# RWKV-7 heads: the steps of neighbouring head pairs interleaved in each engine's order, and the outputs of chunks as products of their own

**Trace summary.** How to read it: one execution, slowest core, us unless ns; L and a number is a source line. 1 busy time by engine, 2 the same in 40 slices (tenths; PEclk the granted TensorE clock), 3 DMA queues, 4 the chain that set the end, 5 groups by cost and what they waited for, 6 DMA issues and landing times. The chain is left out here.

```text
span 3859.0 us, 58757 instructions
## 1 busy us (share of the span) xinstructions
PE 3590.3 (93%) x23227; PEld 2970.6 (77%) x23227; DVE 2494.1 (65%) x4099; ACT 1541.6 (40%) x2185; POOL 1765.1 (46%) x945
## 2 busy tenths in 40 slices
PE   6999998999999999999999788888799999989998
PEld 4777776778999999978888466666678875767887
DVE  5687785778999888689998754565356405533221
ACT  3555554324333455433333333545232224533222
POOL 5333332335877555688887232111244432324443
PEclk9999998999999999999999898888899999989999
DMA  4333324864887588999999253000146422112232
GB/s 179 107 101 97 113 97 147 269 202 138 303 272 252 199 298 293 313 370 365 371 368 333 86 185 106 3 3 14 45 164 215 154 90 83 66 49 90 97 97 89
DMA packets 244654, 658.04 MB, mean 171 GB/s; under 512 B 25368, under 2 KB 109976, under 8 KB 238528
## 3 DMA queue, kind: packets, MB, share of 16 engines
q1 hardware_dynamic: 204096, 495.42, 37.9%
q0 software_dynamic: 36864, 134.23, 9.7%
q10 hardware_dynamic: 3456, 25.17, 1.9%
HBM read 591.73 MB, written 63.01 MB: 170 GB/s over the span
## 5 line engine op out<-in xcount | busy, mean ns | idle before, releaser
L2491 POOL TENSOR_TENSOR ff_wl<-wf,ff_wh 128x1024 fp32r<-128x1024 f32 x132 | 308.9, 2340 | 430.1 <-ACT ff_wh L2565 430.1
L1909 POOL TENSOR_TENSOR peer_wl<-wf,peer_wh 128x1024 fp32r<-128x1024 f32 x182 | 442.7, 2433 | 101.5 <-ACT peer_wh L1927 99.5
L2060 PE MATMUL peer_y<-peer_xh,peer_wh 128*128 128x384 f32 (+1 forms) x1152 | 401.4, 348 | 14.5 <-DVE peer_xl L2170 7.4
L2061 PE MATMUL peer_y<-peer_xl,peer_wh 128*128 128x384 f32 (+1 forms) x1152 | 394.5, 342 | 0.0
L2062 PE MATMUL peer_y<-peer_xh,peer_wl 128*128 128x384 f32 (+1 forms) x1152 | 394.2, 342 | 0.0
L660 POOL TENSOR_TENSOR br_wl<-wf,br_wh 128x1024 fp32r<-128x1024 f32 x80 | 199.4, 2493 | 375.0 <-ACT br_wh L868 375.0
L2565 ACT ACTIVATE ff_wh<-wf 128x1024 fp32r<-128x1024 f32 x132 | 136.3, 1034 | 506.7 <-PE ff_acc L2527 336.9
L2115 PE MATMUL peer_y<-peer_wh,peer_twh 128*128 128x512 f32 x768 | 299.9, 391 | 4.6 <-DVE peer_twl L2362 4.5
L2117 PE MATMUL peer_y<-peer_wl,peer_twh 128*128 128x512 f32 x768 | 298.9, 389 | 0.0
L2116 PE MATMUL peer_y<-peer_wh,peer_twl 128*128 128x512 f32 x768 | 298.8, 389 | 0.0
L688 PE MATMUL br_bank<-br_xh,br_wh 128*128 128x512 f32 x640 | 257.0, 402 | 0.6 <-POOL br_wl L660 0.6
(11 more groups left out here) (653 smaller groups left out, 9098.8 us busy)
## 6 DMA issues: line engine op xcount, KB each, us to landing
wf<-in_w_gu SPq DMA_DIRECT2D x88, 512.0 KB, 3.5
wf<-in_v SPq DMA_DIRECT2D x86, 512.0 KB, 6.3
wf<-in_u SPq DMA_DIRECT2D x85, 512.0 KB, 4.5
wf<-in_w_in SPq DMA_DIRECT2D x80, 512.0 KB, 3.5
mix_aw<-in_w_ada SPq DMA_DIRECT2D x24, 1024.0 KB, 8.3
acts<-peer_aout SPq DMA_DIRECT2D x128, 192.0 KB, 4.6
gates<-peer_gout SPq DMA_DIRECT2D x12, 2048.0 KB, 7.4
peer_gout<-acts SPq DMA_DIRECT2D x128, 192.0 KB, 7.6
```

The costliest lines, as they stand in the source:

```text
L1909: nc.gpsimd.tensor_tensor(wl[:, t % SLOTS], wf[t % LOADS], wh[:, t % SLOTS], ALU.subtract).then_inc(w_low, 1)
L2060: nc.tensor.matmul(out, wh[:, slot, k], xh[:, k, 0:n], start=(k == 0), stop=False)
L2061: nc.tensor.matmul(out, wh[:, slot, k], xl[:, k, 0:n], start=False, stop=False)
L2491: nc.gpsimd.tensor_tensor(w_l[:, 0:n], wf[:, u % SLOTS, 0:n], w_h[:, 0:n], ALU.subtract).then_inc(w_low, 1)
```

**Old kernel.**

| what | us |
|---|---|
| median of 3 runs | 3855.22 |
| the profiled execution, time / span | 3860.71 / 3859.0 |
| TensorE busy in the span | 3590.3 (93%) |
| VectorE / ScalarE / GpSimd busy | 2494.1 / 1541.6 / 1765.1 |
| the RWKV heads, first to last instruction | 2375.6 to 2740.4 of the span |

**Task.**

```python
def _rwkv7_step(state, inp):
    r_t, w_t, k_t, v_t, a_t, b_t = inp
    sa = jnp.einsum('bhvk,bhk->bhv', state, a_t)
    state = state * w_t[:, :, None, :] + sa[..., None] * b_t[:, :, None, :] + v_t[..., None] * k_t[:, :, None, :]
    y = jnp.einsum('bhvk,bhk->bhv', state, r_t)
    return state, y
# in _rwkv7_mix: a_t = -kk, b_t = kk * a, with kk the keys at unit norm, and then
    _, y = lax.scan(_rwkv7_step, state0, (tm(rh), tm(wh), tm(kh), tm(vh), tm(-kk), tm(kk * ah)))
    mu = jnp.mean(y, -1, keepdims=True)
    var = jnp.mean(jnp.square(y - mu), -1, keepdims=True)
    y = ((y - mu) * lax.rsqrt(var + GN_EPS)).reshape(B, S, D) * gn_w + gn_b
    bonus = (jnp.sum(rh * kh * r_k, -1, keepdims=True) * vh).reshape(B, S, D)
    return ((y + bonus).astype(x.dtype) * g) @ w_out
```

**Modification.** A round i now holds steps of up to four pairs: preparation of pair i + 1 (`nxt`), products and levels 1 to 3 with `q4` of pair i (`cur`), levels 4 and 5, transitions, chain and outputs of pair i - 1 (`prv`), and the output's scale of pair i - 2 (`old`). There are eleven rounds, -1 to 9. The outputs within chunks (`yw`) go to banks of the ring and are copied out by ScalarE, the outputs from states before (`yb`) go to another bank and are added by VectorE; before, both were summed in `gy`, beside the chain. `wc` has three buffers, the masks `lev` alternate across pairs. The orders of ScalarE and VectorE are changed in the same way as TensorE's; ScalarE's is left out here, and of the two orders shown the lines that go, which stand in the kernel above.

```diff
--- before.py
+++ after.py
+def rwkv_rounds():
+    for i in range(-1, RW_PAIRS + 2):
+        yield i, *(0 <= j < RW_PAIRS for j in (i + 1, i, i - 1, i - 2))
...
                 def outputs_within(j):
+                    result("qm", j)
                     result("ark", j)
-                    pe.wait_ge(states, 7 * j + 7)
+                    first = begin("yw", j)
                     for c in range(CHUNKS):
-                        at = (c // 2) * CHUNK
                         for h in range(2):
-                            out = ybank[HALVES[h], c % 2, at:at + CHUNK]
-                            nc.tensor.matmul(out, piece("qm", j, h, c), piece("arb", j, h, c), start=(c < 2), stop=False)
+                            out = paired(first, c % 2, h, c)
+                            nc.tensor.matmul(out, piece("qm", j, h, c), piece("arb", j, h, c), start=True, stop=False)
                             last = nc.tensor.matmul(out, piece("vtm", j, h, c), piece("ark", j, h, c), start=False,
-                                                    stop=False)
-                    last.then_inc(y_within, 1)
+                                                    stop=True)
+                    last.then_inc(rounds, 1)
 
                 def outputs_before(j):
                     result("ht", j)
-                    pe.wait_ge(y_within, j + 1)
+                    pe.wait_ge(states, 7 * j + 7)
+                    out = bank[:, begin("yb", j)]
                     for c in range(1, CHUNKS):
-                        at = (c // 2) * CHUNK
                         for h in range(2):
-                            last = nc.tensor.matmul(ybank[HALVES[h], c % 2, at:at + CHUNK], piece("st", j, h, c),
-                                                    piece("ht", j, h, c), start=False, stop=(c >= CHUNKS - 2))
-                    last.then_inc(y_ready, 1)
+                            last = nc.tensor.matmul(out[HALVES[h], c * CHUNK:(c + 1) * CHUNK], piece("st", j, h, c),
+                                                    piece("ht", j, h, c), start=True, stop=True)
+                    last.then_inc(rounds, 1)
...
+                for i, nxt, cur, prv, old in rwkv_rounds():
+                    if cur:
+                        pe.wait_ge(at_bt, i + 1)
+                        product_of("at", i, "bt", "at")
                     if prv:
+                        grow(i - 1, 4)
                     if nxt:
                         pe.wait_ge(squared, i + 2)
                         head_sums("nk", i + 1, buf("sq", i + 1))
+                    if cur:
+                        product_of("x0", i, "at", "bt")
+                    if nxt:
+                        lora("lw", i + 1)
+                    if prv:
+                        level(i - 1, 5)
+                    if old:
+                        pe.wait_ge(rows_v, i - 1)
+                        turn("vb", i - 2, buf("bhm", i - 2))
+                    if prv:
+                        turned(i - 1, 4)
+                    if nxt:
+                        lora("lg", i + 1)
+                    if prv:
+                        grow(i - 1, 5)
+                    if cur:
+                        turned(i, 0)
+                    if prv:
+                        turned(i - 1, 5)
+                    if cur:
+                        level(i, 1)
+                        pe.wait_ge(kt_made, i + 1)
+                        product_of("akt", i, "kt", "at")
+                    if prv:
+                        result("y5", i - 1)
+                        result("atm", i - 1)
+                        product_of("p", i - 1, "y", "atm")
+                        result("m1", i - 1)
+                        product_of("qm", i - 1, "y", "m1")
+                    if cur:
+                        grow(i, 1)
+                    if prv:
+                        result("p", i - 1)
+                        result("bhm", i - 1)
+                        product_of("ft", i - 1, "p", "bhm")
+                        chain(i - 1, 0)
+                        result("arb", i - 1)
+                        product_of("ht", i - 1, "p", "arb")
+                        outputs_within(i - 1)
+                        chain(i - 1, 1)
+                    if cur:
+                        level(i, 2)
+                        turned(i, 1)
+                    if nxt:
+                        lora("la", i + 1)
+                    if cur:
+                        pe.wait_ge(bh_kh, i + 1)
+                        turn("bhm", i, buf("bh", i))
+                    if prv:
+                        chain(i - 1, 2)
+                    if cur:
+                        pe.wait_ge(rt_made, i + 1)
+                        product_of("arb", i, "bt", "rt")
+                    if prv:
+                        chain(i - 1, 3)
+                    if cur:
+                        grow(i, 2)
+                    if prv:
+                        chain(i - 1, 4)
+                    if nxt:
+                        pe.wait_ge(rows_k, i + 2)
+                        turn("nb", i + 1, buf("ka", i + 1))
+                    if cur:
+                        product_of("ark", i, "kt", "rt")
+                    if prv:
+                        chain(i - 1, 5)
+                    if cur:
+                        turn_heads("atm", i, buf("at", i))
+                    if prv:
+                        chain(i - 1, 6)
+                    if cur:
+                        turned(i, 2)
+                        level(i, 3)
+                    if prv:
+                        outputs_before(i - 1)
+                    if cur:
+                        result("akt", i)
+                        result("vtm", i)
+                        product_of("m1", i, "akt", "vtm")
+                    if nxt:
+                        turn("vtm", i + 1, v_of(i + 1))
+                    if cur:
+                        grow(i, 3)
+                    if prv:
+                        result("yb", i - 1)
+                        block_sums("mu", i - 1, buf("y", i - 1))
+                    if cur:
+                        level(i, 4)
+                        turn("khm", i, buf("kh", i))
+                        turned(i, 3)
+                        pe.wait_ge(rk_made, i + 1)
+                        block_sums("bo", i, buf("sq", i))
                     if prv:
                         pe.wait_ge(squares, i)
                         head_sums("va", i - 1, buf("x", i - 1))
...
+                def output_sum(j):
+                    dve.wait_ge(kept_s, R.place["yw", j])
+                    y = buf("y", j)[:, CHUNK:S]
+                    kept(tt(y, y, read("yb", j)[:, CHUNK:S], ALU.add), "yb", j)
...
+                for i, nxt, cur, prv, old in rwkv_rounds():
+                    if cur:
+                        first_factors(i)
+                        end_factors(i)
+                    if prv:
+                        kept(tt(buf("bon", i - 1), v_of(i - 1), read("bo", i - 1), ALU.mult), "bo", i - 1)
+                    if cur:
+                        masked("at", i, "AT", strict64[:])
+                    if prv:
+                        grown("x4", i - 1)
+                    if old:
+                        output_inverse(i - 2)
+                    if cur:
+                        first_inverse(i)
+                    if old:
+                        output(i - 2)
+                    if prv:
+                        grown("x5", i - 1)
+                    if cur:
+                        key_factors(i)
+                        bonus_factors(i)
+                        masked("akt", i, "akt", strict64[:])
+                        grown("x1", i)
                     if prv:
                         first_state(i - 1)
+                    if cur:
+                        reading_factors(i)
+                    if prv:
+                        kept(tt(blocks(buf("ht", i - 1)), blocks_of(read("ht", i - 1)), by_parity(buf("rt", i - 1)), ALU.add),
+                             "ht", i - 1)
+                    if nxt:
+                        key_inverse(i + 1)
                     if prv:
                         next_state(i - 1, 1)
+                    if nxt:
+                        decays_of(i + 1)
                     if prv:
                         next_state(i - 1, 2)
                         next_state(i - 1, 3)
+                    if cur:
+                        masked("arb", i, "arb", C.keep64[:])
                     if prv:
                         next_state(i - 1, 4)
+                    if cur:
+                        grown("x2", i)
+                    if nxt:
+                        unit_keys(i + 1)
                     if prv:
                         next_state(i - 1, 5)
+                    if cur:
+                        masked("ark", i, "ark", C.keep64[:])
                     if prv:
                         next_state(i - 1, 6)
                     if nxt:
+                        weighted_keys(i + 1)
+                    if prv:
```

(218 more changed lines are left out.)

33 lines of the change are left out of this document (9 added, 24 removed).

**Effect.** Faster: a run takes 1.2% less time than it did.

The changed kernel takes 3809.88 us, median of 4 runs (3801.4 to 3813.31), beside 3856.76 us before: 46.9 us less, a ratio of 0.9875 with a 95% interval of 0.9857 to 0.9894. The profiled execution has a span of 3806.6 us (3859.0 before). The windows of the changed kernel, as in the earlier trace rows: the first pair alone, seven full rounds (from the second pair's `at` to the first leftover step behind the eighth round), one of these rounds, and what is left at the end.

The account below looks back on a forecast made before the run. TensorE was taken to bound the RWKV heads, with waits for other engines in each round. Seven rounds times 5 us, 35 us less, take 3855 to 3820 us, filling and draining about unchanged; predicted 3820 us, range 3798 to 3852 us.

Parts of the forecast that it names:

- TensorE binds the heads: RWKV heads: TensorE bounds the work but is not full, busy 34.2 us of each 41.2 us round.
- the direction: Whole kernel: faster 0.77, within 0.2% 0.08, slower 0.15.
- the waits one by one: TensorE in each round: for `ht`, then `bt`/`at` of the next pair, up to 3.0 us; squares 1.6, spread 1.6 at most.
- squares and spread: TensorE's waits for the outputs' squares, 1.6 us a round, and the key norms' spread, 1.6 us at most.
- The size of a round: Seven full rounds in the heads: 36 us each after the change, from 41.2 us before.
- 31 us of TensorE's work: Each round: TensorE work left at full clock, about 31 us, an estimate.
- the ring of six banks and VectorE's runs: Each round: in-order evictions and VectorE's runs of factors can still hold TensorE, so 36 us rather than 31.
- 35 were forecast: Seven rounds in the heads: 5 us less each, 35 us less in all.
- The clock: After waits four transposes take 1.12 us instead of 0.66; five such products cost some 2.5 us a round.
- Filling and draining: Start and end of the heads: about as long; first half-pair 22.1 us now at start, second 35.2 us still at end.
- The way to the other side: Strict engine orders with three pairs inside: two 4 us waits a round make 43.5 us, kernel 3871 us; slower 0.15.
- one late eviction: For example VectorE's four decay steps between two states: it holds the ring and all three pairs, 4 us a wait.

**Why the prediction was right, and where its sizes were off.**

The main cause is the order of the steps, not the outputs as own products. With the new order and the old outputs the kernel took 3808.0 us beside 3854.9 before, as much as the whole change gave; with the new outputs in the old order it took 3855.0, no difference. In seven rounds TensorE's waits for other engines fell from 52.6 to 5.9 us.

- That TensorE binds the heads but waits for producers in each round was right, and so was the direction. The one place that was tested by itself is the turn of a round, from the end of one pair's levels to the start of the next one's: there VectorE worked from 2509.4 to 2520.9 us without a break (factors of the next pair, output of the pair before, `ht`, first state, `AT`), while TensorE ran at a granted clock of 0.60 in the first half and then waited 2.9 us for `ht`. Moving the three output steps (2.2 us) and their product `vb` out of that run into the next round, in the old order otherwise, gave 15.1 of the 46.9 us. The other 32 us were not taken apart; that they come from the rest of that run and from TensorE's waits for ScalarE's squares of the outputs and spread of the key norms is argued from the traces.
- The prediction named the waits one by one (`ht` up to 3.0 us a round, squares and spread 1.6 us each at most) and not what stands behind them. A wait is not worth its own length: with the result of `ht` alone taken ahead of the output steps, its wait of 18.8 us in seven rounds went, and waits of 15.3 us came at the next product that needed VectorE; the kernel took 3861.5 beside 3854.9 us.
- The size of a round was the term that was off: 36 us forecast, 33.8 measured. The forecast was 31 us of TensorE's work and 5 us kept for the ring of six banks and VectorE's runs. Measured were 29.8 us of work, 0.8 us of waits for other engines, and 3.1 us in breaks amid small products, which the prediction did not have. The waits came out far smaller than forecast and the breaks took part of that back, so the 2.2 us by which the round missed hide two larger errors; that they partly cancelled is luck. In the profiled executions seven rounds gained 51.5 us where 35 were forecast; the medians of the kernel differ by 46.9.
- The breaks are TensorE waiting for instructions: all 17 in the seven rounds end 1.2 to 1.6 us after a packet of the instruction queue has ended. With 2 us of spare products a round put into that stretch they shrank from 21.7 to 6.2 us, and the kernel took 3809.0 us, no more than the changed kernel's 3809.9.
- The clock was named and undersized: 2.5 us a round forecast, 4.4 measured (TensorE busy for 34.2, then 29.8 us for nearly the same products, at 0.88 and 0.99). Whether they are a gain beside that of the waits is not settled: with TensorE kept busy by spare products in two of the waits, and the order as before, the clock rose to 0.96 and the kernel gained only 6.6 us. The spare products' own time is in that figure, so it is no measure of what the clock is worth alone.
- Filling and draining, taken as unchanged, were 6.3 us longer and 7.0 us shorter, and cancel.
- The way to the other side was one late eviction that holds the ring and all pairs, two waits of 4 us a round. (On its own 36 us these make 44 us a round and 3875 us, not 43.5 and 3871.) It did not come: no wait of TensorE for another engine's result in the seven rounds was longer than 1.3 us. A longer path still costs something: 0.5 to 0.6 us more on ScalarE in each of a pair's five levels made the seven rounds 7.1 us longer in the changed kernel and 3.1 us in the kernel before, of 17 to 21 us added.

**What to carry to other kernels.**

Split a round into stretches and compare busy times of the engines in each, before pricing its waits: an average of 24 us in 41 hid a stretch in which VectorE was the bottleneck, and 2.2 us of its work taken out of that stretch, with one product of TensorE, paid 15.1 us. Work that nobody waits for (the last scaling of an output) is the first to move a round later, and its place in every engine's order has to be checked, since a step moved behind its first reader makes a wait of its own (24.0 us in seven rounds here).

**What the runs showed of the hardware.**

TensorE broke off in the middle of products for 0.5 to 2.0 us at a time, about twice a round, where some 64x64 products follow each other at 64 instructions in 0.5 us (32 products and 32 weight loads in the records). The DMA view of the changed kernel has the instruction queue at work in the seven rounds; packets, MB and share of the engines:

```profile
q8 instruction: 51, 0.84, 1.5%
```

That is 16.5 KB a packet by these rounded figures (16384 bytes each in the packets' records) and 7.3 packets a round. The Trainium skill, "Advanced Engine Details and Errata", section ISA Cache, gives lines of 16 KB with 256 instructions each; the packets' size agrees, and so do the 249 to 253 products and weight loads between one break and the next. By that figure, an estimate: 917 products and 916 weight loads a round are 7.2 lines, about what the queue was seen to bring.

The breaks follow the packets: all 17 in the seven rounds end 1.2 to 1.6 us after one has ended. At 64 instructions in 0.5 us, the 250 or so between two breaks take 2.0 us, an estimate, and no two packets of these rounds begin less than 3.3 us apart. The kernel before had 50 such packets in its seven rounds of 288.1 us, and the view of its waits there lists no break without a releaser. Longer instructions among the short ones made the breaks shrink, from 21.7 to 6.2 us.
